# Eight-core decoder step: x tiles of 512, attention output per head, reordered conv blocks, norm over eight banks, and reciprocal square roots as exp(-0.5 ln(v+eps))

## The chip, the cores and the metric

The kernel runs on 8 cores of one Trainium2 chip, each with the same program on its own data. A core has five engines with a queue each: TensorE (PE, its weight loads PEld), VectorE (DVE), ScalarE (ACT), GpSimd (POOL) and SyncE (SP), which here only issues DMAs. Every engine works its queue in order; an instruction that waits for a semaphore holds up all that stand behind it on that engine. The metric is the device time of the slowest core in microseconds.

## The reference

One inference step of a two-layer decoder, 2048 channels wide, for 8 prompts of 2048 tokens and 128 sample sequences of 4 tokens. Layer 0 is attention in three head groups of different dilation, layer 1 a causal Conformer convolution; a squared-ReLU MLP follows each.

```python
# layer 0
h = rms_norm(x, attn_norm);  q, k, v = h @ w_qkv          # 9216 columns
o = merge over 3 groups of softmax(q k^T + alibi) v       # 8 heads x 128 per group
x = x + o @ w_o                                           # 1024 -> 2048
x = x + square(relu(rms_norm(x, mlp_norm[0]) @ w_up[0])) @ w_down[0]
# layer 1
a, b = split(rms_norm(x, conv_norm) @ w_pw1 + b_pw1);  u = a * sigmoid(b)
z = depthwise_conv31([history, u]) + b_dw
x = x + silu(layer_norm(z)) @ w_pw2 + b_pw2
x = x + square(relu(rms_norm(x, mlp_norm[1]) @ w_up[1])) @ w_down[1]
y = rms_norm(x, final_norm)
# rms_norm: x * rsqrt(mean(x*x) + 1e-6) * g;  layer_norm: with rsqrt(var + 1e-5)
```

Outputs are y for both parts, the new key/value rows and the new conv states.

## The kernel before, in words

Each core takes one prompt (2048 tokens) and 16 sample sequences (64 tokens). Activations lie transposed, channels on the 128 partitions (16 blocks j of 128) and tokens along the row, in one hand-divided SBUF arena; PSUM is 8 banks of 512 f32. Python emits the instructions; the order of emission is the order of each engine's queue, and a bookkeeping class adds the semaphore waits that readers and writers of a region need. The helpers `mm` (L259), `act` (L267), `pool_add` (L889), `dve_stt` (L892) and `dve_tt` (L895) record nearly all operations, so most lines in the profile are theirs.

**Prologue.** x comes in 8 tiles of 256 tokens and one of 64 (`x_load`, L385, on SP, four quarters of four channel blocks). `x_norm` (L387 to L408) squares the quarters on ACT, sums them on POOL (L399) into one of two buffers, adds over partitions by four f32 matmuls with a matrix of constants, takes the square root on ACT and the reciprocal on DVE (L404), and makes sixteen products on DVE (L406) into hT. Two such tiles feed six qkv groups of 16 matmuls.

**Attention.** 24 units (8 head slots, 3 groups) with the projections of the next unit in between; weights stream through POOL's queue. The merged output of a head slot goes to DRAM as oTd (L646).

**Two passes** of 1024 tokens (the second has the 64 sample tokens too), each of: the output projection wo (L963 to L1000), MLP 0 (`do_mlp`, L1003), conv, layer norm with pw2, MLP 1 with the output y. Weight slabs lie in a ring of three, filled by DMAs on POOL's queue; a pw1 slab (L762) is two DMAs, and the second waits until the first has landed. oTd is loaded twice, for either half of the output columns, by `load_oT` (L957, SP), which reads it as one region. After each residual sum `prep` (L911) writes x times the norm's gain to hT (DVE, L915), squares x (ACT) and adds the square (POOL); `stats` (L926) sums over partitions and makes the reciprocal root (L931).

**Conv**, 16 blocks j: `pw1_mm`/`pw1_ev` project a tile and gate it (sigmoid on ACT, product on DVE into ub, the convolution's input u); `u_fin` transposes u in 32x32 blocks (L1165 to L1171); `bd_expand` copies four quarters of block-diagonal conv weights, loaded from bdb (L1103), half on DVE (L1109) and half on ACT; `conv_mm` multiplies 64 times by views of the transposed u that step through columns 32 apart; `z_fin` transposes the result back to z (L1185, L1187), adds the bias (ACT), squares z (ACT) and adds z and its square to two sums (POOL). Block j's projection is emitted ahead of block j-1's conv. **Layer norm and pw2** follow: each channel block is normalised over all tokens at once, the first four output blocks of two tiles take eight PSUM banks.

## Time and profile before

| | us |
|---|---|
| runs | 6742.81, 6748.72, 7642.29; median 6748.72 |
| profiled execution | 6723.38, span 6721.8 on core 7 (cores: 6692.7 to 6721.8) |
| mean granted TensorE clock | 0.943 to 0.946 of full speed on all cores |
| PE busy | 6016.9, 90% of the span |
| DVE, ACT, POOL busy | 2437.3 (36%), 1294.7 (19%), 878.7 (13%) |
| PE's share of the chain of waits that ended last | 80% |

The run of 7642.29 is a disturbed one. TensorE's busy share is a mean over stages that differ much, so the stages are read one by one: a stage's busy time beside its length tells how much TensorE idles there, and the timeline of the stage tells for whom it waits.

### The profile page before, as it was taken

What the parts mean: (1) busy time and instruction counts of PE and PEld (TensorE: products, weight loads), DVE (VectorE), ACT (ScalarE), POOL (GpSimd) and SP (SyncE); (2) the same over time, 40 slices, a digit from 0 to 9 for tenths busy, and PEclk for the clock granted to TensorE, in tenths of its full rate; (3) what the DMA queues carried; (4) which work ended last, traced back from release to release, by engine and by line L of the source; (5) the groups of instructions that cost most, each with busy time, mean ns of one, the idle gap of its engine ahead of it and who ended that gap; (6) DMA issues with size and microseconds to landing.
All of it is one profiled execution on the core that took longest, in us unless ns stands there. A gap on an engine that the chain in (4) does not pass through costs nothing.

```text
span 6721.8 us, 98092 instructions; the slowest of 8 cores (6692.7 to 6721.8 us)
## 1 busy us (share of the span) xinstructions
PE 6016.9 (90%) x36980; PEld 2972.3 (44%) x36980; DVE 2437.3 (36%) x3891; ACT 1294.7 (19%) x2247; POOL 878.7 (13%) x884
## 2 busy tenths in 40 slices
PE   3499999993999998979999996999997887999997
PEld 1255555541444443434444443444444543444443
DVE  3322222221423234454323235333325566333234
ACT  1132222221110102442010112011013333110102
POOL 2100000000200003222000023000003223000002
PEclk7699999996999999989999998999998878999998
DMA  4276666659444446545545456444435444445453
GB/s 107 42 138 116 120 114 114 114 105 174 76 77 80 76 76 115 78 88 93 80 74 77 76 108 136 70 69 76 75 65 115 68 76 91 69 72 76 69 70 79
DMA packets 425374, 603.84 MB, mean 90 GB/s; under 512 B 34000, under 2 KB 300624, under 8 KB 421520
## 3 DMA queue, kind: packets, MB, share of 16 engines
q0 software_dynamic: 317952, 453.34, 44.0%
q1 hardware_dynamic: 106960, 144.22, 7.1%
q8 instruction: 304, 4.98, 0.3%
q14 instruction: 158, 1.29, 0.1%
HBM read 987.53 MB, written 75.09 MB: 158 GB/s over the span
## 4 chain that ended last, share of the span: by engine, by line
PE 80%; DMA 6%; DVE 6%; issue 2%; POOL 2%; ACT 2%; SPq 1%; DVEq 0%; ACTq 0%; POOLq 0%
PE ps L259 79%; ACT arena L267 2%; DVE arena L895 2%; POOL arena L889 2%; DMA arena<-wpw 1%; DMA kv2p<-arena 1%; DVE arena L406 1%; DMA arena<-bdb 1%; SPq L909 1%; DVE arena L1109 1%; DMA arena<-wo 0%; DMA arena<-oTd 0%; POOL arena L399 0%; DMA arena<-xpT 0%; PE ps L263 0%
## 5 line engine op out<-in xcount | busy, mean ns | idle before, releaser
L259 PE MATMUL ps<-arena 128*128 128x512 bf16 (+7 forms) x36572 | 5999.5, 326 | 672.4 <-POOL arena L399 125.3
L259 PEld LDWEIGHTS ps<-arena 128*128 128x128 bf16 (+1 forms) x36572 | 2945.9, 100 | 3700.0 <-issue 855.6
L267 ACT ACTIVATE arena<-arena 128x512 bf16<-128x512 f32 (+8 forms) x1518 | 937.9, 623 | 4208.9 <-PE ps L259 1813.8
L895 DVE TENSOR_TENSOR arena<-arena,ps 128x512 f32<-128x512 f32 (+1 forms) x1360 | 798.9, 593 | 1094.3 <-PE ps L259 1087.4
L892 DVE SCALAR_TENSOR_TENSOR arena<-ps,arena 128x512 f32<-128x512 f32 (+1 forms) x725 | 434.4, 603 | 1493.7 <-PE ps L259 1492.6
L889 POOL TENSOR_TENSOR arena<-arena 128x512 f32<-128x512 f32 (+2 forms) x458 | 511.8, 1128 | 747.9 <-ACT arena L267 632.4
L267 ACT ACTIVATE arena<-ps 128x512 bf16<-128x512 f32 (+8 forms) x621 | 309.6, 525 | 931.4 <-PE ps L259 693.6
L278 DVE CAST arena<-ps 128x512 bf16<-128x512 f32 (+1 forms) x210 | 133.0, 633 | 752.7 <-ACT arena L267 337.4
L744 POOL DMA_DIRECT2D arena<-wup x64 | 73.5, 1149 | 1542.0 <-PE ps L259 1542.0
L752 POOL DMA_DIRECT2D arena<-wdown x64 | 56.1, 876 | 1642.9 <-PE ps L259 1642.9
L1109 DVE COPY arena<-arena 32x512 bf16<-32x512 bf16 x256 | 115.6, 451 | 211.9 <-DMA arena<-bdb 197.3
L892 DVE SCALAR_TENSOR_TENSOR arena<-arena 128x512 bf16<-128x512 f32 (+3 forms) x176 | 116.4, 683 | 165.6 <-DMA convpT<-arena 69.1
L915 DVE TENSOR_SCALAR arena<-arena 128x512 bf16<-128x512 f32 (+1 forms) x240 | 159.5, 664 | 27.7 <-DVE arena L895 1.9
L593 DVE TENSOR_TENSOR arena<-arena,ps 128x512 f32<-128x512 f32 x128 | 129.5, 1059 | 6.7 <-PE ps L259 6.7
L568 DVE TENSOR_TENSOR arena<-arena 128x512 bf16<-128x512 bf16 (+1 forms) x160 | 65.1, 407 | 174.9 <-ACT arena L267 170.2
L483 POOL DMA_DIRECT2D arena<-ck x72 | 38.1, 529 | 504.1 <-PE ps L259 501.8
L895 DVE TENSOR_TENSOR arena<-ps,arena 128x512 f32<-128x512 f32 x165 | 92.4, 592 | 20.5 <-PE ps L259 19.0
L406 DVE SCALAR_TENSOR_TENSOR arena<-arena 128x256 bf16<-128x256 f32 (+1 forms) x144 | 89.5, 621 | 15.4 <-DVE arena L404 0.5
L399 POOL TENSOR_TENSOR arena<-arena 128x1024 f32<-128x1024 f32 (+1 forms) x27 | 59.1, 2188 | 235.3 <-ACT arena L267 235.3
L895 DVE TENSOR_TENSOR arena<-arena 128x1024 f32<-128x1024 f32 (+1 forms) x56 | 79.9, 1471 | 2.5
L931 DVE RECIPROCAL arena<-arena 128x512 f32<-128x512 f32 (+1 forms) x20 | 55.3, 2781 | 60.1 <-ACT arena L267 60.1
L762 POOL DMA_DIRECT2D arena<-wpw x32 | 37.0, 1156 | 301.4 <-DMA arena<-wpw 172.4
(46 smaller groups left out, 441.1 us busy)
## 6 DMA issues: line engine op xcount, KB each, us to landing
arena<-wup POOLq DMA_DIRECT2D x64, 2048.0 KB, 18.0
arena<-wdown POOLq DMA_DIRECT2D x64, 2048.0 KB, 13.6
...
```

The source lines that it names most:

```text
L259: return P.op("tensor", lambda h: h.matmul(out, lhsT=lhsT, rhs=rhs, start=start, stop=stop, **kw), reads=reads, writes=writes, pe_accum=acc)
L267: return P.op("scalar", lambda h: h.activation(out=out, in_=in_, func=func, **kw), reads=reads, writes=writes)
L278: return dve(lambda h: h.tensor_copy(out=out, in_=in_), reads, writes)
L406: dve(lambda h, j=j: h.scalar_tensor_tensor(out=hTa[:, j, t0:t0 + tn], in0=xst[b][:, j, :tn], scalar=cv[:, CV_GAT + j:CV_GAT + j + 1], in1 ...
L593: dve(lambda h, av=av, bv=bv: h.tensor_tensor(out=av, in0=av, in1=bv, op=ALU.add), [bres[bk], r_], [r_])
L744: P.dma("gpsimd", lambda h: h.dma_start(out=wv, in_=wup[i][:, s * 512:(s + 1) * 512].rearrange("(kc p) n -> p kc n", p=128)), slabsem[si], ...
L889: P.op("gpsimd", lambda h: h.tensor_tensor(out=out, in0=out, in1=in_, op=ALU.add), reads=reads, writes=writes)
L892: dve(lambda h: h.scalar_tensor_tensor(out=out, in0=in0, scalar=scalar, in1=in1, op0=op0, op1=op1), reads, writes)
L895: dve(lambda h: h.tensor_tensor(out=out, in0=in0, in1=in1, op=op), reads, writes)
L909: P.dma("sync", lambda h: h.dma_start(out=xres[:, j, t0:t0 + tn], in_=src), s_xl[j][ti], writes=[r_x[j][ti]])
L915: dve(lambda h: h.tensor_scalar(out=hT[:, j, t0:t0 + tn], in0=xv, scalar1=cv[:, g + j:g + j + 1], scalar2=None, op0=ALU.mult), [r_x[j][ti] ...
L1109: dve(lambda h, dst=dst, src=src: h.tensor_copy(out=dst, in_=src), [r_bst[b]], [r_bd[q]])
```

## The change

1. Prologue: x tiles of 512 tokens, two buffers, one tile ahead; the Squares of the next tile are emitted before a tile's qkv groups, its norm matmuls and products behind the third group; qkv groups use six banks there.
2. All reciprocal square roots are ln and exp on ACT.
3. oTd is read per head: seven heads, then the eighth; in pass 0 its load is issued on ACT's queue, and the second copy in SBUF is made by ACT from the first.
4. The gain in `prep` is applied on ACT ahead of the Square.
5. y units are emitted one by one behind down units; the last tiles run in the order 2, 0, 1; the end waits on one engine only.
6. Conv: ub is zeroed on POOL; block-diagonal loads are issued two quarters ahead; u is transposed into one buffer and copied by ACT, so that the conv's columns are contiguous (32, in pass 1 now 64 with gaps instead of 48); `z_fin` is split in `z_a` (transposes, bias) and `z_b` (squares, sums), and `z_b` is emitted behind `bd_expand`.
7. Layer norm goes by tile: the first tile alone over eight banks (eight output blocks), the others between evictions.

```diff
+    def rsqrt_eps(out, in_, epsv, eps, reads, writes):
+        act(out, in_, AF.Ln, reads + [r_const], writes, bias=epsv)
+        act(out, out, AF.Exp, writes, writes, scale=-0.5)
...
+    TT5 = [(0, 512), (512, 512), (1024, 512), (1536, 512), (2048, NS)]
+    r_hT = [[reg(f"hT{j}_{i}", O_HA + j * 1056, 1056) for j in range(16)] for i in range(5)]
...
+    def x_sq(i, q):
+        t0, tn = TT5[i]
+        b = i % 2
+        av, sv = acc4[:, :, :tn], sqx[:, :, :tn]
+        xv = xst[b][q][:, :, :tn]
+        if q == 0:
+            act(av, xv, AF.Square, [r_xs[b][q]], [r_acc4])
+        else:
+            act(sv, xv, AF.Square, [r_xs[b][q]], [r_sqx])
+            P.op("gpsimd", lambda h: h.tensor_tensor(out=av, in0=av, in1=sv, op=ALU.add), reads=[r_sqx, r_acc4], writes=[r_acc4])
...
+            mm(banks[bk][:, :tn], onesd, acc4[:, q, :tn], q == 0, q == 3, [r_const, r_acc4], [bres[bk]], acc=(q > 0))
+        rsqrt_eps(rsA[:, :tn], banks[bk][:, :tn], epsr, RMS_EPS, [bres[bk]], [r_rsA])
...
+    w_load(0)
     x_load(0)
-    w_load(0)
     x_load(1)
-    w_load(1)
-    x_load(2)
+    for q in range(4):
+        x_sq(0, q)
+        if q == 1:
+            w_load(1)
     x_norm(0)
     for ti in range(5):
-        for i in ([8] if ti == 4 else [2 * ti, 2 * ti + 1]):
-            if i > 0:
-                x_norm(i)
-            if i + 3 < 9:
-                x_load(i + 3)
+        if ti + 1 < 5:
+            for q in range(4):
+                x_sq(ti + 1, q)
+        n = 0
         for u in range(2):
             for w in range(3):
                 qkv_group(u, w, ti)
-    regs_x = r_acc4 + [r_sqx]
-    inherit([r for w in r_qkv[2] for r in w], regs_x)
-    late_b = [r for rr in r_xs[1:] for r in rr] + r_rsA
-    inherit(r_Vn + r_Pb + r_Pf + r_E + [r_num, r_den] + r_oTst + [r_tab, r_Pfs, r_Vsn, r_Pfn, r_Pbn, r_rds] + r_Pbs, late_b)
-    for w in range(2):
-        for i in range(3):
-            inherit([r_cr[i][w]], r_xs[0])
+                n += 1
+                if n == 3 and ti + 1 < 5:
+                    x_norm(ti + 1)
+                    if ti + 2 < 5:
+                        x_load(ti + 2)
...
-                dve(lambda h: h.tensor_scalar(out=hT[:, j, t0:t0 + tn], in0=xv, scalar1=cv[:, g + j:g + j + 1], scalar2=None, op0=ALU.mult),
-                    [r_x[j][ti], r_const], [r_h[j][ti]])
+                act(hT[:, j, t0:t0 + tn], xv, AF.Copy, [r_x[j][ti], r_const], [r_h[j][ti]], scale=cv[:, g + j:g + j + 1])
...
+        def load_oT(ps_, eng):
+            inherit(r_oT2[0] + r_oT7[0], [r for j in range(8, 16) for r in r_h[j]])
+            for s0, s1, rr, ss in ((0, 7, r_oT2, s_oTl), (7, 8, r_oT7, s_oT7)):
+                for ti, (t0, tn) in enumerate([(0, 512), (512, 512), (1024, NS)][:2 + ps_]):
+                    P.dma(eng, lambda h, ti=ti, t0=t0, tn=tn, s0=s0, s1=s1: h.dma_start(
+                        out=oTl[0][ti][:, s0:s1, :], in_=oTd.rearrange("p (s t) -> p s t", s=8)[:, s0:s1, ps_ * 1024 + t0:ps_ * 1024 + t0 + tn]),
+                        ss[ti], reads=r_oTd[s0:s1], writes=[rr[0][ti]])
...
-            load_oT(0)
-        load_oT(1)
+            load_oT(0, "scalar")
...
+                if d2 == 0 and n == 4:
+                    inherit(r_oT2[1] + r_oT7[1], r_a[0] + r_a[1])
+                    for t in range(nt):
+                        act(oTl[1][t], oTl[0][t], AF.Copy, [r_oT2[0][t], r_oT7[0][t]], [r_oT2[1][t], r_oT7[1][t]])
...
+                olast = [2, 0, 1] if (ps_ == 1 and gnext is None) else order
...
+                            if j >= 2:
+                                for _ in range(2 if j < 4 else 1):
+                                    if ys_todo:
+                                        y_unit(*ys_todo.pop(0))
...
+                bst_load(4 * j + q + 2)
+
+        def ub_zero(j):
+            ui = j % 2
+            z = ub[ui][:, 0:32] if ps_ == 0 else ub[ui][:, 1056:1568]
+            P.op("gpsimd", lambda h: h.memset(z, 0.0), writes=[r_ub[ui]])
...
-                dve(lambda h: h.transpose(out=uTc[:, 0:1536], in_=ub[ui][:, 32:1568]), [r_ub[ui]], [r_uT])
-                dve(lambda h: h.transpose(out=uTp[:, 0:1024], in_=ub[ui][:, 0:1024]), [r_ub[ui]], [r_uT])
-                dve(lambda h: h.transpose(out=uTp[:, 1024:1536], in_=hist), [r_hist], [r_uT])
+                dve(lambda h: h.transpose(out=uR[:, 0:1056], in_=ub[ui][:, 0:1056]), [r_ub[ui]], [r_uT])
+                dve(lambda h: h.transpose(out=uRb[:, 34::2, :], in_=blk(ub[ui][:, 1056:1568])), [r_ub[ui]], [r_uT])
+                dve(lambda h: h.transpose(out=uRb[:, 33::2, :], in_=blk(hist)), [r_hist], [r_uT])
...
+            act(uA[ui], uRb.rearrange("p a c -> p c a"), AF.Copy, [r_uT], [r_ub[ui]])
...
                 conv_mm(j - 1)
-                z_fin(j - 1)
+                z_a(j - 1)
+                if j + 1 < 16:
+                    ub_zero(j + 1)
             u_fin(j)
             bd_expand(j)
+            if j >= 1:
+                z_b(j - 1)
         conv_mm(15)
-        z_fin(15)
+        z_a(15)
+        z_b(15)
...
+        w2 = [slab_take(), slab_take()]
+        bk0 = [next_bank(ALLB) for _ in range(8)]
+        for k in range(16):
+            ln_apply(k, 0)
+            for j in range(8):
+                wv, si = w2[j // 4]
+                jj = j % 4
+                mm(banks[bk0[j]], wv[:, k, jj * 128:(jj + 1) * 128], sT[k][:, 0:512], k == 0, k == 15,
+                   [slabres[si], r_s[k][0]], [bres[bk0[j]]], acc=(k > 0))
...
+        for j in range(8):
+            pw2_ev(j, 0, bk0[j])
+            for _ in range(nt - 1):
+                ln_apply(*todo.pop(0))```

How this moves instructions: first **ACT, one conv block of pass 1**. `32x16x32` is a copy of block-diagonal weights; the 512-wide rows that wait for gpsimd or for ACT itself are Squares, those that wait for vector alone the sigmoids. Before:

```order
L267 ACTIVATE arena<-arena 128x64 [waits evector_2,dpark2_91]
L267 ACTIVATE arena<-arena 128x1024
L267 ACTIVATE arena<-arena 128x512 [waits escalar_3,egpsimd_4] x2
L267 ACTIVATE arena<-arena 128x64 [waits escalar_3,egpsimd_4]
L267 ACTIVATE arena<-arena 32x16x32 [waits dbd0_109,evector_2]
```

and with the change:

```order
L268 ACTIVATE arena<-arena 128x64 [waits evector_2,dpark6_91]
L268 ACTIVATE arena<-arena 128x1024
L268 ACTIVATE arena<-arena 128x2080 [waits evector_2]
L268 ACTIVATE arena<-arena 32x16x32 [waits dbd0_105,evector_2]
L268 ACTIVATE arena<-arena 32x16x32 [waits escalar_3]
L268 ACTIVATE arena<-arena 32x16x32 [waits dbd1_106,evector_2]
L268 ACTIVATE arena<-arena 32x16x32 [waits escalar_3]
L268 ACTIVATE arena<-arena 32x16x32 [waits dbd0_105,evector_2]
L268 ACTIVATE arena<-arena 32x16x32 [waits escalar_3]
L268 ACTIVATE arena<-arena 32x16x32 [waits dbd1_106,evector_2]
L268 ACTIVATE arena<-arena 32x16x32 [waits escalar_3]
L268 ACTIVATE arena<-arena 128x512 [waits egpsimd_4]
L268 ACTIVATE arena<-arena 128x512 [waits escalar_3,egpsimd_4]
L268 ACTIVATE arena<-arena 128x64 [waits escalar_3,egpsimd_4]
L268 ACTIVATE arena<-arena 128x512 [waits evector_2] x2
```

The Squares have moved from ahead of the eight copies to behind them, and a copy of 128x2080 that waits for VectorE's transposes stands ahead of the eight.

**POOL, at the start of conv in pass 1.** `wpw1` is a half of a pw1 slab, `sconvT` the conv history. Before:

```order
L762 DMA arena<-wpw1 128x16x256 [waits dslab0_7,etensor_121]
L762 DMA arena<-wpw1 128x16x256 [waits dslab0_7]
L1090 MEMSET arena 128x2048 x4
L1160 DMA arena<-sconvT 128x512 [waits evector_2,egpsimd_4,dy0_105,dbd0_109,dbd1_110,dy1_106,dy2_107,dy3_108]
L1160 DMA arena<-sconvT 128x512 [waits dhist_111,evector_2]
```

and with the change:

```order
L772 DMA arena<-wpw1 128x16x256 [waits dslab0_7,etensor_117]
L772 DMA arena<-wpw1 128x16x256 [waits dslab0_7]
L1102 MEMSET arena 128x2048 x4
L1134 MEMSET arena 128x512 [waits egpsimd_4,evector_2,dy0_101,dbd0_105,dbd1_106,dy1_102,dy2_103,dy3_104]
L1134 MEMSET arena 128x512
```

The zeroing of the two u buffers, which the first products into them must wait for, now stands on POOL's queue behind a slab's second half and four memsets.

**ACT in the prologue**, from a tile's first Square to the next tile's; rows of `arena<-ps` without `arena` behind them are copies of qkv groups. With the change:

```order
L268 ACTIVATE arena<-arena 128x2048 [waits dxs0_0_10,egpsimd_4]
L268 ACTIVATE arena<-arena 128x2048 [waits dxs0_1_11]
L268 ACTIVATE arena<-arena 128x2048 [waits dxs0_2_12,escalar_3,egpsimd_4]
L268 ACTIVATE arena<-arena 128x2048 [waits dxs0_3_13,escalar_3,egpsimd_4]
L268 ACTIVATE arena<-ps 128x512 [waits etensor_1] x2
L268 ACTIVATE arena<-ps,arena 128x512 [waits evector_2,etensor_1]
L268 ACTIVATE arena<-arena 128x512 [waits escalar_3]
L268 ACTIVATE arena<-ps 128x4x128 [waits etensor_1]
L268 ACTIVATE arena<-arena 128x2048 [waits dxs1_0_14,egpsimd_4]
```

Logarithm and exponential stand between the second and the third copy, and the next tile's first Square behind the third.

## Rows read from the trace of the kernel before

**Rows 1.** Busy time by stretch: length, engines' busy us (instructions), clock, DMA share, GB/s.
```profile
0.00:312.00 312.00, 128.79 (x552) 66.19 (x552) 113.29 (x173) 49.41 (x69) 61.43 (x35) 0.75 0.27 69
...
1573.00:1670.00 97.00, 0.07 (x1) 0.11 (x2) 2.99 (x3) 0.00 (x0) 3.76 (x4) 0.50 1.02 202
...
2646.00:2980.00 334.00, 291.23 (x2020) 160.56 (x2021) 147.00 (x275) 147.56 (x214) 98.91 (x79) 0.89 0.52 82
...
5130.00:5550.00 420.00, 350.58 (x2498) 206.83 (x2497) 246.68 (x399) 156.03 (x255) 112.52 (x119) 0.80 0.46 73
5550.00:5690.00 140.00, 99.67 (x593) 47.35 (x594) 92.24 (x111) 47.35 (x66) 47.92 (x42) 0.84 0.42 94
```

**Rows 2.** Timeline, TensorE in the prologue: start, us, instruction, idle before and its releaser.
```profile
74.24 23.28 PE L259 MATMUL ps<-arena 128*128 128x512 bf16 x96 [12.33 <-DVE arena L406]
...
139.13 23.26 PE L259 MATMUL ps<-arena 128*128 128x512 bf16 x96 [12.44 <-DVE arena L406]
```

**Rows 3.** Timeline, prologue: ACT, POOL and VectorE.
```profile
34.51 1.06 ACT L267 ACTIVATE arena<-arena 128x1024 f32<-128x1024 f32 x1 [2.58 <-POOL arena L399]
35.77 2.34 POOL L399 TENSOR_TENSOR arena<-arena 128x1024 f32<-128x1024 f32 x1 [1.35 <-ACT arena L267]
...
47.95 15.06 DVE L406 SCALAR_TENSOR_TENSOR arena<-arena 128x256 bf16<-128x256 f32 x16
```

**Rows 4.** Timeline, end of attention: POOL's weight slab, TensorE.
```profile
1635.47 0.88 POOL L735 DMA_DIRECT2D arena<-wo  x1 [53.91 <-issue]
...
1669.92 10.37 PE L259 MATMUL ps<-arena 128*128 128x512 bf16 x40 [97.95 <-DMA arena<-oTd]
```

**Rows 5.** Timeline, change of pass: TensorE.
```profile
4093.25 6.99 PE L259 MATMUL ps<-arena 128*128 128x512 bf16 x24 [36.81 <-DVE arena L895]
```

**Rows 6.** Timeline, one long conv block of pass 0.
```profile
2842.84 1.24 DVE L1185 STREAM_TRANSPOSE arena<-ps 128x1024 f32<-128x1024 f32 x1
...
2849.42 1.14 POOL L762 DMA_DIRECT2D arena<-wpw  x1 [9.21 <-DMA arena<-wpw]
...
2860.73 1.37 DVE L1109 COPY arena<-arena 32x512 bf16<-32x512 bf16 x4 [14.16 <-DMA arena<-bdb]
...
2868.00 1.24 DVE L1185 STREAM_TRANSPOSE arena<-ps 128x1024 f32<-128x1024 f32 x1
```

**Rows 7.** Groups by form, 5130 to 5550: busy us, mean ns, idle before, releasers.
```profile
L259 PE MATMUL ps<-arena 128*128 128x48 bf16 x992 | 85.7, 260 | 14.9 <-DVE arena L1109 14.9
L267 ACT ACTIVATE arena<-arena 32x512 bf16<-32x512 bf16 x125 | 78.4, 627 | 58.1 <-DVE arena L1109 51.5
...
L267 ACT ACTIVATE arena<-arena 128x512 f32<-128x512 f32 x64 | 43.0, 677 | 47.8 <-DVE arena L895 23.3 <-POOL arena L889 21.8 <-ACT arena L267 0.3
...
L259 PE MATMUL ps<-arena 128*128 128x64 bf16 x512 | 24.7, 216 | 54.4 <-DVE arena L895 54.4
...
L267 ACT ACTIVATE arena<-arena 128x1024 f32<-128x1024 f32 x15 | 17.0, 1135 | 0.0
L267 ACT ACTIVATE arena<-arena 128x64 f32<-128x64 f32 x47 | 14.9, 318 | 152.2 <-DVE arena L1168 96.4 <-POOL arena L889 26.6 <-DVE arena L895 19.9
```

**Rows 8.** Timeline, one conv block of pass 1: VectorE.
```profile
5227.87 1.25 DVE L1185 STREAM_TRANSPOSE arena<-ps 128x1024 f32<-128x1024 f32 x1 [0.18 <-PE ps L259]
...
5233.98 4.06 DVE L1109 COPY arena<-arena 32x512 bf16<-32x512 bf16 x4
...
5242.74 1.29 DVE L895 TENSOR_TENSOR arena<-ps,arena 128x512 f32<-128x512 f32 x2
...
5250.90 1.25 DVE L1185 STREAM_TRANSPOSE arena<-ps 128x1024 f32<-128x1024 f32 x1 [0.18 <-PE ps L259]
```

**Rows 9.** DMA issues, 5130 to 5550: count, KB each, median us to landing.
```profile
arena<-bdb SPq DMA_DIRECT2D x64, 128.0 KB, 2.7
```

**Rows 10.** Timeline, the end: TensorE's last wait, VectorE's reciprocal.
```profile
6692.12 2.05 PE L259 MATMUL ps<-arena 128*128 128x512 f32 x2 [19.21 <-POOL arena L889]
...
6695.06 3.35 DVE L931 RECIPROCAL arena<-arena 128x512 f32<-128x512 f32 x1 [6.29 <-ACT arena L267]
```

More of the change, by code:

```diff
@@ new lines, in build_program @@
+    o_xq = [[o_xa + q * 2048 for q in range(4)], [o_ring, o_ring + 2048, o_ring + 4096, o_xa + 8192]]
+    o_acc4 = o_xa + 10240
+    o_rsA = o_acc4 + 4096
+    assert o_rsA + 512 <= ARENA_WORDS
+    xst = [[f32v(o, 2048).rearrange("p (j t) -> p j t", j=4) for o in oo] for oo in o_xq]
+    r_xs = [[reg(f"xs{b}_{q}", o, 2048) for q, o in enumerate(oo)] for b, oo in enumerate(o_xq)]
+    s_xs = [[P.dsem(f"xs{b}_{q}") for q in range(4)] for b in range(2)]
+    acc4 = f32v(o_acc4, 2048).rearrange("p (j t) -> p j t", j=4)
@@ L456, in build_program @@
     BQ, BS, BN, BD, BT, BA = [0, 1], [2, 3], 4, 5, 6, 7
+    bq = [[0, 1, 2, 3, 4, 5]]
     s_bdc = P.dsem("bdc")
     r_bdb = Res("bdb")
-    r_oTd = Res("oTd")
+    r_oTd = [Res(f"oTd{i}") for i in range(NH)]
     cnt = dict(sq=0, rt=0, y=0, bst=0, kv=0, pb=0, ps=0)
@@ L877, in build_program @@
     s_cst = [P.dsem("cst0"), P.dsem("cst1")]
-    s_oTl = [[P.dsem(f"oTl{i}_{t}") for t in range(3)] for i in range(2)]
+    s_oTl = [P.dsem(f"oTl{t}") for t in range(3)]
     s_co = P.dsem("convh")
@@ L882, in build_program @@
     late = []
+    r_oT7 = [[Res(f"oT7{i}_{t}") for t in range(3)] for i in range(2)]
+    s_oT7 = [P.dsem(f"oT7_{t}") for t in range(3)]
     def run_late():
@@ L1048, in do_mlp @@
                 if gnext is None and ps_ == 0:
-                    load_oT(0, 1)
-                ys_todo = [(j, t) for t in order[:-1] for j in range(16)]
-                for ti in order:
+                    load_oT(1, "sync")
+                olast = [2, 0, 1] if (ps_ == 1 and gnext is None) else order
+                ys_todo = []
+                done = []
+                for oi, ti in enumerate(olast):
                     for hf in range(2):
@@ new lines, in run_pass, with pw2_unit @@
+        bk0 = [next_bank(ALLB) for _ in range(8)]
[6 more added lines that the diff above has]
+                   [slabres[si], r_s[k][0]], [bres[bk0[j]]], acc=(k > 0))
+        def pw2_unit(w_, j, ti):
+            wv, si = w_
+            t0, tn = tiles[ti]
+            jj = j % 4
+            bk = next_bank(ALLB)
+            for k in range(16):
+                mm(banks[bk][:, :tn], wv[:, k, jj * 128:(jj + 1) * 128], sT[k][:, t0:t0 + tn], k == 0, k == 15,
+                   [slabres[si], r_s[k][ti]], [bres[bk]], acc=(k > 0))
+            pw2_ev(j, ti, bk)
@@ new lines, in run_pass @@
+        todo = [(k, t) for k in range(16) for t in range(1, nt)]
+        for j in range(8):
+            pw2_ev(j, 0, bk0[j])
+            for _ in range(nt - 1):
+                ln_apply(*todo.pop(0))
+        w2.append(slab_take())
+        for jj in range(4):
+            pw2_unit(w2[2], 8 + jj, 0)
+            for _ in range(2 * (nt - 1)):
+                ln_apply(*todo.pop(0))
+        for dsl in range(2):
+            for ti in range(1, nt):
+                for jj in range(4):
+                    pw2_unit(w2[dsl], dsl * 4 + jj, ti)
+            slab_free()
@@ L1292, in run_pass @@
+        for ti in range(1, nt):
+            for jj in range(4):
+                pw2_unit(w2[2], 8 + jj, ti)
+        slab_free()
+        w3 = slab_take()
+        for ti in order:
+            for jj in range(4):
+                pw2_unit(w3, 12 + jj, ti)
+                if ti == 1 and jj == 0:
+                    for t in order[:-1]:
+                        stats(t)
+        slab_free()
         late.append(lambda: stats(1))
```

233 lines of the change are left out of this document (90 added, 143 removed).

## The prediction

> **What bounds the kernel now.** The view by stage comes first [rows 1]. It cuts the span into stretches and sets TensorE's busy time beside their length. Where TensorE has little idle time the change can give nothing, since it shortens hardly any matmul. The places where it idles are these: 0 to 312 us (129 busy of 312), 1573 to 1670 (nothing), the two conv stretches (43 of 334 and 69 of 420 idle), and the norm stretch behind the second of them (40 of 140 idle). So the change is worth what it takes from those places, and each is read from its own timeline, next.
>
> *Prologue.* Two tiles of 256 tokens feed one group of 96 matmuls, and these groups stand 64.9 us apart (74.24 and 139.13), 23.3 us of it work [rows 2]. The rest is one serial chain: a Square of 1.06 us, a POOL add of 2.34 us that must end before the next Square, the norm matmul, a square root, a reciprocal, and sixteen VectorE products, 15.06 us for the sixteen while POOL adds run [rows 3].
>
> *End of attention.* The load of the attention output stands behind 32 x loads on SP's queue, and TensorE waits 97.95 us for it, until 1669.92; POOL waits 53.91 us before its second wo slab [rows 4]. *Pass change:* TensorE waits 36.81 us for VectorE, which first writes the last y tile [rows 5].
>
> *Conv, pass 0.* From the z transpose at 2842.84 to the next at 2868.00 are 25.2 us; in it POOL stands 9.21 us behind a weight slab, its adds come late, ACT's copies behind them too, and VectorE waits 14.16 us for block-diagonal data whose buffer ACT had not freed [rows 6]. *Conv, pass 1.* From 5227.87 to 5250.90 are 23.0 us [rows 8]; the whole stretch gives 420/16 = 26.2 a block.
>
> **The change, part by part** (each sum against the profiled execution, 6723.38 us with a span of 6721.8; the median of the runs, 6748.72, is 25 above it, and the forecast takes the sum off the median).
>
> *A. x tiles of 512.* Per tile: four Squares of 2.0 (twice 1.06, less overhead) and three adds of twice 2.34. Squares two, three and four wait for adds, so the chain is 2 + 2 + 4.7 + 2 + 4.7 + 2 + 4.7 = 22.1 us. Then four norm matmuls, 5 us, and two qkv groups of 23.3/6 = 3.9 each, because ACT's next Squares stand behind a copy of group five: 35.6 us a tile against 64.9. The sixteen products (15.06 us at 256 columns, and at 512 hardly less than 16 x 0.75 = 12) now release one row block each, so a group may start on the first. The first norm needs 2 MB more data, so it ends about 10 us later; the prologue ends near 205 instead of 312: **-107**. If TensorE's groups ran at the lower clock (0.75 is granted on average there) a tile takes 42: -85. If the adds hide better: -120. The logarithm and the exponential replace square root and reciprocal in all stages: where that isn't in a listed wait, matmuls cover it.
>
> *B. Attention output per head, on ACT's queue, copied once by ACT.* The load no longer waits behind 32 loads. The DMA engines are full from 1573 to 1670 (share 1.02, 202 GB/s [rows 1]). If three queues share that evenly, 2 MB of attention output are through when about 6 to 8 MB are, 30 to 40 us on, and the eighth head a little later: a start near 1622, 48 us earlier. Late next are the second half of wo's slab, on POOL, and ACT's copy of 8192 columns (1.135 us per 1024 [rows 7]: 9 us) ahead of the first Squares; I take 14 for both: **-34**, from -15 (transfers nearly as late) to -50.
>
> *C. Pass change.* One y unit behind each down unit instead of the batch, no 3.35 us reciprocal [rows 10], and half the attention traffic. Sixteen products at 0.75 us are 12 us, the wait now is 36.8; I take 22 and the reciprocal: **-19** (-10 to -45). The scaling of hT moves from VectorE to ACT, 0.63 us beside a matmul group of 3.5: nothing, with 20 us of cover; without it ACT would hold 1.3 of every 3.5 us.
>
> *D. Norm over eight banks.* The first matmul needs 512 columns of one tile, not 1088, and no two reciprocals of 3.35 stand before it: 8 to 10 us earlier in each pass. The later tiles' normalisations then stand between evictions, eight at about 2.9 us of VectorE against 13.8 us of matmul, and give much back: **-9** (-25 to +10).
>
> *E. Conv blocks.* Two things go. Block-diagonal copies on VectorE no longer wait for POOL, and conv matmuls read contiguous columns. Two come: an ACT copy of 128x1056 (128x2080 in pass 1), and Squares that now stand on ACT **behind** the eight copies and **ahead** of the next sigmoid. What was beside VectorE's work is now in line with it. Pass 1, from z transpose to z transpose, on ACT: transposes 5.2 us (6.1 now, from 5227.87 to the first copy at 5233.98 [rows 8], and 992 of 3072 columns fall away); copy 2080/1024 x 1.135 = 2.3; eight copies at 0.627 and their gaps 5.4; wait for the loads of the last two quarters, which can be issued only when ACT has copied the first two, about 2 (a landing takes 2.7 [rows 9]); three Squares with their stops for POOL (21.8 + 26.6 us over 16 blocks, 3 each [rows 7]) 5.0; then sigmoid to the next z, as long as now from the end of the sums at 5244.03 to 5250.90 (6.9). With the gaps that is 26.9 against 23.0, +3.9 in each of 16 blocks, +63. The start is later: ub's zeroing on POOL stands behind a slab pair, which holds it 9.21 us [rows 6], and four memsets; I take 9. **+72**; +20 if the loads are there in time and POOL is faster, +110 if the copy costs double. Pass 0 by the same chain: 19.1 us, 20 on average with the slab traffic, against 334/16 = 20.9: -15, and 7 for the start: **-8** (-25 to +15).
>
> For the copy's upper bound: matmuls of 48 strided columns cost 85.7/992 = 0.086 us, of 64 contiguous ones 24.7/512 = 0.048 [rows 7]. The Trainium skill, "SBUF — State Buffer", on its cachelines, says that an access that crosses to a new 16-byte line each time pays a penalty, so that 8 bf16 are the widest free stride; it speaks against ACT's copy, whose reads are 64 bytes apart. It gives no factor for ACT; with the copy doubled pass 1 would come to +109 instead of +72, and the sum to -83, 6666 us; the sum goes by the single price, since a contiguous copy is the nearest row.
>
> *F. End.* The order 2, 0, 1 of the last tiles leaves one y tile instead of a wait of 19.21 us [rows 10] and saves a reciprocal: **-15** (-5 to -20).
>
> Sum: -107 - 34 - 19 - 9 + 72 - 8 - 15 = **-120**: 6748.7 - 120 = **6629 us**, -1.8%. The bounds taken as independent give 62 either way: 6567 to 6691.
>
> **Rivals.**
>
> 1. *ACT does not set the conv period.* If POOL's adds end early, or the copies go faster, TensorE's own work sets it: 351/16 = 21.9 us in pass 1, 291/16 = 18.2 in pass 0. For it: ACT is busy only 156 of 420 us [rows 1]. Against it: the order on its queue is serial, and its idle time lies in waits inside that order. Then E is -69 - 43 + 16 = -96, the sum -280, 6469; half the way there, 6549.
>
> 2. *Conv gets so slow that the whole is slower.* The quarters' loads are issued behind ACT's copies; in pass 0 such a wait lasted 14.16 us beside slab traffic [rows 6]. If half the blocks wait 10 more and the copy doubles, E is +63 + 37 + 80 in pass 1, +75 in pass 0, +16 for the starts: +271 against gains of 184: +87, 6835. It decides from 184/32 = 5.8 us a block.
>
> 3. *x arrives too late.* Half as fast a load stretches the tile to 45 us: A is -70, the sum -83, 6666. For it: POOL, SP and ACT queues share the load at the start. Against it: 69 GB/s on average in that stretch, 202 in 1573 to 1670 [rows 1].
>
> 4. *DMA is full anyway.* The share is 1.02 until 1670, so another queue only reorders the bytes: B is -5, the sum -91, 6658.
>
> **How the numbers follow.** Forecast 0.46, rivals 0.20, 0.08, 0.13, 0.13. Under 2% (135 us: below 6614, above 6884; about what a measurement of this kernel can tell from no change) the forecast's own range puts near half on the fast side, with the first rival all of it: faster 0.42. Slower by over 2% is only the far half of rival 2: 0.04. The rest, 0.54, is within 2%. The range, 6540 to 6705, holds the forecast, rivals 3 and 4, and half of rival 1.
>
> **What would show it.** Prologue: groups of 96 every 35 to 37 us, the sample tile's ending near 205. B: first wo matmul 1622 minus the prologue's gain. Conv pass 1: z transposes 27 to 32 us apart, ACT's Squares directly ahead of the sigmoid, TensorE waiting on VectorE longer than now. The prediction falls if conv periods are shorter than now, if x loads are waited for on ACT in every tile, or if the first wo matmul still waits for the attention output.

## The result and the profile after

The changed kernel takes 6689.36 and 6690.10 us against 6735 to 6749 before: ratio 0.9922, 95% interval 0.9893 to 0.9951. That is 0.8% faster where 1.8% was forecast: near the upper end of the range, and less than half of the forecast change. In many timed runs of these kernels one die (cores 0 to 3, or 4 to 7) ran at a lower clock; such runs are left out of the times, and where the profiled run below is one of them, only the other die's cores are read, and named.

The span went from 6721.8 to 6687.8 us on the slowest core, and from 6707.7 to 6661.1 on the median one. To see where, both traces are cut at the same events on every core: the first transposing matmul of attention, its last one-column matmul, the second pair of statistics matmuls behind each wo, MLP and pw2 stage, and the first and the last of a pass's sixteen z transposes. Medians over the eight cores, us:

| stage | before | after | difference | forecast |
|---|---|---|---|---|
| up to the first attention matmul | 337.7 | 216.5 | -121.2 | A -107 |
| attention | 1230.3 | 1237.9 | +7.6 | 0 |
| wo, pass 0 | 157.7 | 125.5 | -32.3 | B -34 |
| MLP 0, pass 0 | 907.7 | 905.3 | -2.4 | 0 |
| to the first z | 32.5 | 39.7 | +7.2 | E +7 |
| conv, pass 0 | 292.6 | 304.7 | +12.1 | E -15 |
| norm and pw2, pass 0 | 160.8 | 178.5 | +17.7 | D -4 |
| MLP 1, then wo, pass change | 1029.2 | 1020.6 | -8.6 | C -19 |
| MLP 0, pass 1 | 973.2 | 970.7 | -2.5 | 0 |
| to the first z | 44.7 | 52.1 | +7.4 | E +9 |
| conv, pass 1 | 378.2 | 449.3 | +71.2 | E +63 |
| norm and pw2, pass 1 | 178.1 | 190.5 | +12.4 | D -5 |
| MLP 1 and the end | 987.2 | 969.5 | -17.7 | F -15 |

D was forecast as one sum of -9; it is halved here. Three terms hold (A, B, F), the large loss in conv of pass 1 came as forecast, C brought less than half, and two have the wrong sign: the norm over eight banks, and conv of pass 0.

The view by stretch, core 3, with the columns of [rows 1]:

```profile
0.00:212.00 212.00, 115.16 (x520) 50.35 (x520) 67.87 (x101) 48.15 (x54) 70.16 (x33) 0.86 0.47 113
1466.00:1573.00 107.00, 46.89 (x196) 20.05 (x197) 19.22 (x27) 33.22 (x47) 27.78 (x24) 0.69 1.02 196
2501.00:2845.00 344.00, 269.23 (x2018) 131.57 (x2018) 147.53 (x272) 175.17 (x227) 96.40 (x89) 0.88 0.51 80
2845.00:3025.00 180.00, 134.97 (x556) 57.72 (x557) 73.72 (x97) 76.19 (x112) 64.88 (x50) 0.83 0.43 83
5019.00:5526.00 507.00, 326.41 (x2530) 180.26 (x2530) 192.92 (x399) 215.44 (x273) 119.23 (x131) 0.77 0.39 60
5526.00:5718.00 192.00, 142.66 (x817) 66.14 (x818) 90.62 (x149) 90.27 (x168) 70.39 (x69) 0.83 0.41 81
```

In conv of pass 1 (fifth row) TensorE is busy 24 us less than in [rows 1], VectorE 54 less, and ACT 59 more: work has moved to ACT, and the stretch is longer.

**Prologue**, TensorE's timeline, which answers to [rows 2]:

```profile
43.60 5.92 PE L260 MATMUL ps<-arena 128*128 128x512 f32 x8 [43.60 <-POOL arena L404]
...
117.71 27.13 PE L260 MATMUL ps<-arena 128*128 128x512 f32 x104 [9.50 <-POOL arena L404]
154.34 39.89 PE L260 MATMUL ps<-arena 128*128 128x512 f32 x256 [9.50 <-POOL arena L404]
212.12 5.22 PE L260 MATMUL ps<-arena 128*128 128x512 bf16 x16 [17.88 <-DMA arena<-wqh]
```

A tile now takes 36.6 us (117.71 to 154.34; forecast 35.6), with one wait of 9.50 us on POOL in it. The sample tile ends at 194.2 (forecast 205), and the same wait for the next weights follows, as the last line shows: the matmul at 212.12 waited 17.88 us for them.

**End of attention**, ACT's queue and TensorE, against [rows 4]:

```profile
1464.75 32.77 ACTq L964 DMA_DIRECT2D arena<-oTd  x4
1520.17 30.71 PE L260 MATMUL ps<-arena 128*128 128x512 bf16 x128 [54.46 <-DMA arena<-wo]
```

TensorE's wait fell from 97.95 to 54.46 us, and it now ends with a wo slab, not with the attention output.

**Pass change**, VectorE and TensorE, against [rows 5]:

```profile
3947.80 0.75 DVE L903 SCALAR_TENSOR_TENSOR arena<-arena 128x512 f32<-128x512 f32 x1 [7.97 <-DMA ypT<-arena]
...
3977.63 38.00 PE L260 MATMUL ps<-arena 128*128 128x512 bf16 x280 [35.07 <-DVE arena L906]
```

The wait is 35.07 us where it was 36.81: the last tile's sixteen y products are still one batch ahead of wo's sums, and each waits for a y buffer whose store has not landed.

**Conv, pass 1**: groups by form (5060 to 5500), then one block's timeline, against [rows 7] and [rows 8]:

```profile
L260 PE MATMUL ps<-arena 128*128 128x64 bf16 x1440 | 73.9, 233 | 106.2 <-DVE arena L906 106.2
L268 ACT ACTIVATE arena<-arena 32x512 bf16<-32x512 bf16 x115 | 71.9, 625 | 44.1 <-DVE arena L1126 37.3 <-ACT arena L268 0.4
L268 ACT ACTIVATE arena<-arena 128x2080 bf16<-128x2080 bf16 x14 | 52.1, 3718 | 25.5 <-DVE arena L1188 25.5
L268 ACT ACTIVATE arena<-arena 128x512 f32<-128x512 f32 x60 | 40.0, 671 | 47.3 <-DVE arena L906 26.4 <-POOL arena L900 20.6
L1126 DVE COPY arena<-arena 32x512 bf16<-32x512 bf16 x113 | 31.3, 277 | 114.9 <-DMA arena<-bdb 108.5
```

```profile
5196.96 1.25 DVE L1204 STREAM_TRANSPOSE arena<-ps 128x1024 f32<-128x1024 f32 x1 [0.18 <-PE ps L260]
...
5202.73 6.44 ACT L268 ACTIVATE arena<-arena 128x2080 bf16<-128x2080 bf16 x5 [2.15 <-DVE arena L1188]
...
5210.14 0.67 DVE L1126 COPY arena<-arena 32x512 bf16<-32x512 bf16 x2 [6.26 <-DMA arena<-bdb]
...
5215.84 0.63 ACT L268 ACTIVATE arena<-arena 128x512 f32<-128x512 f32 x1 [1.56 <-POOL arena L900]
...
5219.32 0.91 DVE L903 SCALAR_TENSOR_TENSOR arena<-arena 128x512 bf16<-128x512 f32 x1 [5.93 <-ACT arena L268]
...
5225.58 1.25 DVE L1204 STREAM_TRANSPOSE arena<-ps 128x1024 f32<-128x1024 f32 x1 [0.18 <-PE ps L260]
```

Read downwards, this is the forecast chain: z transposes, ACT's copy, the wait for the third quarter of block-diagonal data, Squares with stops for POOL, and only then the sigmoid's product. (The 6.26 us at the third quarter are VectorE's wait; ACT itself waits 1.74 us there, where about 2 was forecast.) From z to z are 28.6 us (23.0 before); the long blocks take 34, and the mean is 29.9 (25.2 before). The copy costs 3.72 us, not 2.3.

**Norm and pw2, pass 0**: TensorE, and one step of ACT and POOL beside it:

```profile
2868.43 45.59 PE L260 MATMUL ps<-arena 128*128 128x512 bf16 x196 [9.92 <-ACT arena L268]
...
2920.89 0.58 PE L260 MATMUL ps<-arena 128*128 128x512 bf16 x1 [5.04 <-ACT arena L268]
2922.73 0.59 PE L260 MATMUL ps<-arena 128*128 128x512 bf16 x1 [1.25 <-ACT arena L268]
...
2937.05 2.65 ACT L268 ACTIVATE arena<-arena 128x512 bf16<-128x512 f32 x4 [2.07 <-POOL arena L900]
...
2939.20 2.48 POOL L900 TENSOR_TENSOR arena<-arena 128x512 f32<-128x512 f32 x2 [2.24 <-ACT arena L268]
```

The first tile works as meant: 45.6 us of solid matmuls. Then TensorE takes tile 1's channel blocks one by one as their Silus come, from 2914 to 2947, and ACT and POOL wait for each other in turns.

### The profile page after: what moved, and what is told of

Read it like the earlier page. It is cut to its first block, busy times and chain, and to the rows that moved or that the text cites. A ratio compares the mean times of both kernels' runs of the same rounds, so it can differ in the third digit from the quotient of the medians.

```text
span 6687.8 us, 97907 instructions; the slowest of 8 cores (6643.1 to 6687.8 us)
## 1 busy us (share of the span) xinstructions
PE 5970.8 (89%) x36948; PEld 2900.5 (43%) x36948; DVE 2152.8 (32%) x3637; ACT 1541.8 (23%) x2580; POOL 898.9 (13%) x912
## 3 DMA queue, kind: packets, MB, share of 16 engines
q14 instruction: 157, 1.29, 0.1%
## 4 chain that ended last, share of the span: by engine, by line
PE 78%; DMA 7%; issue 4%; DVE 4%; POOL 4%; ACT 3%; DVEq 0%; SPq 0%; ACTq 0%; POOLq 0%
PE ps L260 77%; ACT arena L268 3%; POOL arena L900 3%; DMA arena<-bdb 2%; DMA kv2p<-arena 1%; DMA arena<-wo 1%; DMA arena<-wpw 1%; DVE arena L906 1%; POOL arena L404 1%; DMA ypT<-arena 1%; DVE arena L1126 1%; PE ps L264 0%; DVE arena L903 0%; DVE arena L414 0%; DVE arena L1204 0%
## 5 line engine op out<-in xcount | busy, mean ns | idle before, releaser
L260 PE MATMUL ps<-arena 128*128 128x512 bf16 (+7 forms) x36540 | 5954.2, 324 | 693.1 <-DVE arena L906 193.8
L260 PEld LDWEIGHTS ps<-arena 128*128 128x128 bf16 (+1 forms) x36540 | 2874.7, 100 | 3746.5 <-issue 919.0
L268 ACT ACTIVATE arena<-arena 128x512 bf16<-128x512 f32 (+7 forms) x1857 | 1189.7, 663 | 4024.3 <-PE ps L260 1818.9
L906 DVE TENSOR_TENSOR arena<-arena,ps 128x512 f32<-128x512 f32 (+1 forms) x1360 | 798.8, 593 | 1190.8 <-PE ps L260 1183.1
L903 DVE SCALAR_TENSOR_TENSOR arena<-ps,arena 128x512 f32<-128x512 f32 (+1 forms) x725 | 434.8, 604 | 1619.4 <-PE ps L260 1608.9
L900 POOL TENSOR_TENSOR arena<-arena 128x512 f32<-128x512 f32 (+1 forms) x466 | 519.1, 1125 | 737.7 <-ACT arena L268 714.4
L268 ACT ACTIVATE arena<-ps 128x512 bf16<-128x512 f32 (+8 forms) x621 | 308.8, 523 | 851.7 <-PE ps L260 605.6
L762 POOL DMA_DIRECT2D arena<-wdown x64 | 56.1, 876 | 1647.2 <-PE ps L260 1647.2
L903 DVE SCALAR_TENSOR_TENSOR arena<-arena 128x512 f32<-128x512 f32 (+3 forms) x176 | 132.5, 769 | 320.4 <-ACT arena L268 183.8
L1126 DVE COPY arena<-arena 32x512 bf16<-32x512 bf16 x256 | 73.1, 286 | 243.7 <-DMA arena<-bdb 229.2
L906 DVE TENSOR_TENSOR arena<-ps,arena 128x512 f32<-128x512 f32 x165 | 92.1, 589 | 71.2 <-POOL arena L900 49.0
L906 DVE TENSOR_TENSOR arena<-arena 128x512 f32<-128x512 f32 (+1 forms) x144 | 104.1, 754 | 6.7
L414 DVE SCALAR_TENSOR_TENSOR arena<-arena 128x512 bf16<-128x512 f32 (+1 forms) x80 | 58.7, 810 | 83.7 <-ACT arena L268 83.7
L404 POOL TENSOR_TENSOR arena<-arena 128x2048 f32<-128x2048 f32 (+1 forms) x15 | 62.3, 4153 | 110.1 <-ACT arena L268 110.1
L268 ACT ACTIVATE arena<-ps,arena 128x16 bf16<-128x16 f32 (+2 forms) x89 | 32.7, 368 | 185.3 <-PE ps L260 185.2
L772 POOL DMA_DIRECT2D arena<-wpw x32 | 37.2, 1163 | 260.4 <-PE ps L260 146.1
L491 POOL DMA_DIRECT2D arena<-cv x72 | 38.2, 530 | 249.6 <-PE ps L260 249.6
## 6 DMA issues: line engine op xcount, KB each, us to landing
arena<-wqh POOLq DMA_DIRECT2D x24, 1536.0 KB, 14.9
```

What stands on the lines that cost most here:

```text
L260: return P.op("tensor", lambda h: h.matmul(out, lhsT=lhsT, rhs=rhs, start=start, stop=stop, **kw), reads=reads, writes=writes, pe_accum=acc)
L268: return P.op("scalar", lambda h: h.activation(out=out, in_=in_, func=func, **kw), reads=reads, writes=writes)
L404: P.op("gpsimd", lambda h: h.tensor_tensor(out=av, in0=av, in1=sv, op=ALU.add), reads=[r_sqx, r_acc4], writes=[r_acc4])
L491: P.dma("gpsimd", lambda h, src=src, w=w: h.dma_start(out=cring[i][w], in_=src), s_cr[i][w], writes=[r_cr[i][w]])
L900: P.op("gpsimd", lambda h: h.tensor_tensor(out=out, in0=out, in1=in_, op=ALU.add), reads=reads, writes=writes)
L903: dve(lambda h: h.scalar_tensor_tensor(out=out, in0=in0, scalar=scalar, in1=in1, op0=op0, op1=op1), reads, writes)
```

## The experiments

All are read by the stage table above. From e1 to e7 a kernel is the changed one with the edit shown. The first four:

**e1, no repack copy.**

```diff
+        uV = uR.rearrange("p (a c) -> p c a", c=32)
...
-            act(uA[ui], uRb.rearrange("p a c -> p c a"), AF.Copy, [r_uT], [r_ub[ui]])
...
-                mm(zps[:, c, 0:NB], bdt[c // 8][:, c % 8, 0, :], uA[ui][:, c, 1:NA], ...
+                mm(zps[:, c, 0:NB], bdt[c // 8][:, c % 8, 0, :], uV[:, c, 1:NA], ...
```

> The changed kernel without ACT's repack copy: the conv matmuls read the transposed u in 64-byte steps, as before the change; all else is as changed. The copy takes 3.72 us (128x2080) and 2.00 us (128x1056) in the changed kernel. Theory 1 (the copy lies in ACT's chain that sets the conv period): conv of pass 1 shortens by about 16 x 3.7 = 59 us, pass 0 by 16 x 2.0 = 32. Rival 2 (the loss comes from the Squares being moved ahead of the next sigmoid, and the copy only fills time in which ACT would wait for block-diagonal loads): under 15 us in either pass. Rival 3 (contiguous columns are worth more than the copy costs): conv gets longer, since 64 strided matmuls of 64 columns cost about 0.115 us against 0.05, 4 us a block.

On cores 0 to 3 conv fell from 305.7 to 286.6 in pass 0 (6 under the kernel before) and from 450.0 to 409.4 in pass 1. The copy lies on the chain, but for 19 and 41 us where theory 1 said 32 and 59. It is not all of pass 1's loss. Part of what is missing is what rival 3 named: without the copy TensorE reads in 64-byte steps, and its matmuls of 64 columns take longer (core 2, 5060 to 5440; a third of the row are the sample tile's projections, whose columns are contiguous in both kernels):

```profile
L260 PE MATMUL ps<-arena 128*128 128x64 bf16 x1271 | 114.5, 264 | 51.2 <-DVE arena L906 51.2
```

That is 0.090 us a matmul against 73.9/1440 = 0.051 with the copy; the 64 conv matmuls of one block take 7.2 us against 3.4. So 19 and 41 are net of slower matmuls; rival 3 had the price right and the sign wrong.

**e2, Squares first.**

```diff
                 z_a(j - 1)
+                z_b(j - 1)
...
             bd_expand(j)
-            if j >= 1:
-                z_b(j - 1)
```

> The changed kernel with z_b (Squares and sums) directly behind z_a again, ahead of u_fin and the block-diagonal copies; repack copy kept. Theory 1: ACT's queue is a serial chain in either order; the Squares then fill the 1.7 us that ACT waits for the transposes, but the copy waits for the Squares: pass 1 changes by -25 to +10 us, pass 0 by -10 to +25, because POOL's adds stand behind a weight slab's wait again. Rival 2 (the order is the loss): pass 1 shortens by 50 us or more, back to the 378 us between first and last z transpose that it had before the change.

Pass 1 fell to 424.0 (-25), pass 0 to 299.5 (-5). The order is the smaller half; the rival's 50 is out. Pass 1 lies at the edge of what theory 1 allowed.

**e3, the norm's sums on VectorE.**

```diff
-            if ti == 1 and k % 2 == 1:
-                pool_add(zv, accA[:, t0:t0 + tn], [rx, r_accA[ti]], [rx])
-            else:
-                dve_tt(zv, zv, accA[:, t0:t0 + tn], ALU.add, [rx, r_accA[ti]], [rx])
+            dve_tt(zv, zv, accA[:, t0:t0 + tn], ALU.add, [rx, r_accA[ti]], [rx])
```

> The changed kernel with the layer norm's second sum of tile 1 always on VectorE (half of them are on POOL). After the first eight output blocks TensorE waits about 33 us in pass 0 for Silus of tile 1, one by one; in the trace every pair of them takes 4.72 us, with ACT waiting for POOL in it. Theory 1 (POOL's adds stand between ACT's Squares and Silus): the stretch from the last conv transpose to the end of pw2 shortens by 10 to 20 us in each pass. Rival (VectorE bounds those pairs): under 4 us, or longer, since VectorE gets eight more sums of 0.69 us.

```profile
2927.91 0.59 PE L260 MATMUL ps<-arena 128*128 128x512 bf16 x1 [1.88 <-ACT arena L268]
2929.97 0.59 PE L260 MATMUL ps<-arena 128*128 128x512 bf16 x1 [1.47 <-ACT arena L268]
```

TensorE's timeline: a Silu every 2.1 to 2.5 us instead of two in 4.7 to 7. Norm and pw2 fell by 11.5 us in pass 0, but by 2 in pass 1: the forecast held for the first alone. In pass 1 the rival holds, as VectorE's timeline shows there:

```profile
5601.64 0.75 DVE L903 SCALAR_TENSOR_TENSOR arena<-ps,arena 128x512 f32<-128x512 f32 x1
5602.31 4.83 DVE L906 TENSOR_TENSOR arena<-arena 128x512 f32<-128x512 f32 x8
5607.09 0.75 DVE L903 SCALAR_TENSOR_TENSOR arena<-ps,arena 128x512 f32<-128x512 f32 x1
```

VectorE works without a gap, 5.45 us from one eviction to the next, and ACT waits for it and no longer for POOL; in the changed kernel such a step takes 5.5.

**e4, the gain on VectorE.** The `act(hT..., AF.Copy, scale=...)` of `prep` is the `tensor_scalar` of before again.

> The changed kernel with the norm's gain applied on VectorE again (tensor_scalar) instead of ACT. Theory 1: it is covered nearly everywhere; only the pw2 stretch, where ACT holds Silus behind it, shortens by 3 to 8 us a pass, and the change of pass, where VectorE was the bound, lengthens by 0 to 8. Rival (moving it to ACT is part of what the norm stretch lost, some 28 us in both passes): pw2 shortens by 10 us or more in each pass.

On cores 4 to 7 norm and pw2 took 173.0 in pass 0 (178.7 with the change) and 196.5 in pass 1 (190.3); the pass change stayed within 1 us. So the gain on ACT costs 6 us in pass 0, as theory 1 had it, and saves 6 in pass 1, which neither theory had. Over both passes it is nothing: the rival is out, and the move is not the bulk of what the norm stretch lost.

**e5, both conv edits undone** (e1 and e2 together).

> The changed kernel with both conv edits of ACT undone: no repack copy, and Squares directly behind z_a. Alone, the first took 18.1 and 40.6 us from the conv stretches (pass 0 and 1, first to last z transpose), the second 5 and 25. Theory (both lie in the same serial ACT chain and add): pass 1 near 449 - 41 - 25 = 383, within 10 of the 378 before the change; pass 0 near 282, 10 below the 292.6 before. Rival (each alone already frees the chain and the next wait takes over, the loads of the last two quarters that are issued behind ACT's copies): pass 1 at 400 to 410.

Pass 1: 385.8, so the two add (41 and 25, together 64), and 8 us over the kernel before are left. Pass 0: 292.9, as before the change, where 282 was forecast: there the two don't add, and with the copy gone (e1) the Squares are better behind the block-diagonal copies, by 6 us.

**e6, zeroing on VectorE.**

```diff
-            P.op("gpsimd", lambda h: h.memset(z, 0.0), writes=[r_ub[ui]])
+            dve(lambda h: h.memset(z, 0.0), [], [r_ub[ui]])
```

> The changed kernel with ub's zeroing on VectorE instead of POOL. The stretch from MLP 0's last statistics to the first z transpose is 7.2 and 7.4 us longer than before the change. Theory (the zeroing stands on POOL behind a weight slab's second half and four memsets): that stretch shortens by 5 to 8 us in each pass, the conv stretches themselves by under 5. Rival (the later start comes from the first block's copy on ACT and from Squares): under 2 us.

The way to the first z: 32.7 and 46.3 (-7.0 and -5.8). The zeroing's place on POOL's queue is the later start.

**e7, layer norm by channel block.** The section from the normalisation to the end of pw2 as in the kernel before.

> The changed kernel with the layer norm by channel block over all tokens and four output blocks of two tiles over the eight banks, as before the change; the rest as changed. Theory (the new grouping leaves tile 1's Silus behind evictions, Squares and POOL sums): the stretch from the last z transpose to the end of pw2 falls to 155 in pass 0 and 172 in pass 1, 6 below the 160.8 and 178.1 before the change, since two reciprocals are gone. Rival (the loss lies in the gain's move to ACT or in ACT's logarithm and exponential): it stays above 168 and 184.

157.1 and 169.6: 21 us less than with the change in each pass, and 4 and 8 less than before it. That is more than the whole of the loss in D, so the grouping is its cause. What the 4 and 8 us under the kernel before come from is not shown: e7 still has ln and exp in place of reciprocals, and the gain on ACT. TensorE's timeline of pass 0 there:

```profile
2877.20 6.98 PE L260 MATMUL ps<-arena 128*128 128x512 bf16 x24 [11.96 <-ACT arena L268]
...
2915.92 74.41 PE L260 MATMUL ps<-arena 128*128 128x512 bf16 x344 [1.73 <-ACT arena L268]
```

It works in bursts while the norm lasts, some 39 us, and then without a gap; the eight-bank form had a solid start and paid 33 us later.

**e8, the prologue alone**: the kernel before with x tiles of 512, `x_sq`/`x_norm` one ahead and six banks for qkv, and nothing else.

> The kernel before with the prologue part alone (x tiles of 512, one ahead, six banks, logarithm and exponential there). Theory: the first attention matmul is near 216 us instead of 338, and everything behind it takes as long as before, so the whole gains 115 to 122 us, some 6587. Rival (part of the prologue's gain is given back in attention, which took 7.6 us longer in the changed kernel, because key/value stores and weight loads that the long prologue had hidden now fall into it): attention is 5 to 10 us longer here too, 6595.

```profile
die 0 (median of its cores): 6593.3 us, clock 0.951
die 1 (median of its cores): 6600.3 us, clock 0.950
```

6607.31 us in its one run. The median core takes 6596.6 us, 111 less than the kernel before (115 to 122 forecast) and 65 less than with the whole change. The first attention matmul is at 214.6, and wo of pass 0 takes 161.0, so B's gain of 32 to 36 does not come with the prologue; which of B's parts brings it (the load per head, its queue, ACT's copy) was not tried. Attention took 1238.4 here, which the rival asked for. But in the other kernels with the same prologue and attention it took 1237 to 1246 (e1 to e6), 1231 to 1233 (e7, e9, e10) and 1228 (e11), in the changed kernel's own trace the medians of the two dies lie 11 apart (1244 and 1233), and the kernel before has one trace. So whether these 8 us belong to the edit or to the run stays open.

**e9 and e10, a version from the findings.** e9: no repack copy, Squares late in pass 0 only, zeroing on VectorE, norm by block. e10: e9 with two transposed buffers and 48 columns in pass 1, as before the change.

```diff
-        NB = 32 if ps_ == 0 else 64
-        NA = NB + 1
+        NB = 32 if ps_ == 0 else 48
...
+            cur_v = uTc.rearrange("p (b c) -> p c b", c=32)
+            prev_v = uTp.rearrange("p (b c) -> p c b", c=32)
```

> The changed kernel with what the runs so far speak for: no repack copy, Squares behind the block-diagonal copies in pass 0 only, ub zeroed on VectorE, layer norm by block. If the stage times add (216 to attention, 1239, 126, 905, then 33 + 287 + 157 in pass 0, 908, 112, 970, then 46 + 386 + 170 in pass 1, 948 and 21): 6524 us for the median core, about 6535 for the slowest, 0.969 of the kernel before. If gains overlap (the start of conv and its length through the same POOL and ACT queues): 6545 to 6560.

> The same with the conv's data layout of before the change: 48 columns in pass 1 from two transposed buffers, 64 strided columns no more. Theory (the 7 us a pass-1 conv that is left against before, 385.8 to 378.2, come from 64 strided columns, 4 us more of TensorE a block, partly on the path to the next z): pass 1 falls to 376 to 380, the whole to 6528. Rival (they come from the loads issued two quarters ahead and behind ACT's copies): it stays at 384 to 388.

e9: ratio to the kernel before 0.9716 (0.9688 to 0.9745), median 6545.18. e10: 0.9694 (0.9628 to 0.9759), median 6530.77. On the median core 6520.1 and 6512.4, where adding stages gave 6524 for e9; its slowest core was forecast at about 6535, or at 6545 to 6560 if gains overlap, and the runs, 6541 to 6552, do not decide between the two. Conv of pass 1 is 391.9 and 382.4: with 48 columns from two buffers it is 9.5 us shorter, the size of e5's rest of 8, though 382.4 itself lies between what theory (376 to 380) and rival (384 to 388) asked for, and e11, with the same conv, has 386.4 on cores 0 to 3 where e10 has 383.3. Why e9 has 391.9 where e5 has 385.8 is not shown; zeroing on VectorE alone left this stretch as it was (e6: 450.1 against 449.3).

**e11, y products between wo units**, on top of e10.

```diff
+                for _ in range(2):
+                    if ylate:
+                        ylate.pop(0)()
...
-                    late.append(lambda: y_tile(1))
+                    if ps_ == 0:
+                        late.append(lambda: stats(1))
+                        ylate.extend([lambda jy=jy: y_unit(jy, 1) for jy in range(16)])
+                    else:
+                        late.append(lambda: y_tile(1))
```

> e10 with one more edit at the change of pass: the sixteen y products of pass 0's last tile, which in the changed kernel still stand as one batch on VectorE ahead of wo's first sums (TensorE waits 35.1 us there, VectorE itself up to 8 us a product for a y buffer whose store has not landed), are emitted two behind each wo unit from the fourth on. Theory (the batch, paced by its stores, holds wo's sums and so PSUM): the stretch from MLP 1's last statistics to wo's in pass 1 shortens from 112 by 17 to 28 us, the whole to about 6505. Rival (the x loads of the next pass bound it, since they stand behind the same stores on SP's queue and share the DMA engines): under 8 us, TensorE then waits on x loads for tile 1's sums.

On cores 0 to 3 wo of pass 1 takes 90.4 us against 109.6 in e10 on the same cores, -19; the span is 6491.1 against 6508.1. The one run that counts took 6514.71 us, against 6525.8 to 6535.6 for e10 and 6505 forecast. TensorE at that place, first in e10, then in e11 (core 2):

```profile
3868.24 4.72 PE L260 MATMUL ps<-arena 128*128 128x512 bf16 x21 [0.22 <-issue]
3908.38 11.97 PE L260 MATMUL ps<-arena 128*128 128x512 bf16 x44 [35.42 <-DVE arena L907]
```

```profile
3870.42 16.78 PE L260 MATMUL ps<-arena 128*128 128x512 bf16 x76 [0.16 <-issue]
3892.89 3.57 PE L260 MATMUL ps<-arena 128*128 128x512 bf16 x8 [5.68 <-DVE arena L908]
```

The wait of 35.42 us is gone; one of 5.68 is what shows of the next bound. The batch on VectorE was the cause, not the x loads.

## Why the prediction was wrong, step by step

- **A, right in mechanism, 14 us too small.** 36.6 us a tile against 35.6 worked out (its terms, 22.1, 5 and twice 3.9, add to 34.9). Most of the rest is the first tile: the sample tile ended 11 us before the 205 forecast, and 8 of them were there at the start, since the first norm matmul came at 43.60 (41.95 in the kernel before) and not 10 us later.
- **B, right.** -32 against -34, and the next wait is the wo slab, as said. Its parts were not tried one by one.
- **C, the step failed.** I priced the y batch at its VectorE work plus some waiting, 22 us, and took the change's "one unit behind each down unit" for all of it. The last tile's batch did not move, and its price is the stores' landing: 40 us from 3937 to 3977. The wait itself went from 36.81 to 35.07 us and wo from 114.0 to 112.6; most of the -8.6 lies in MLP 1 (915.2 to 907.9). e11 shows what the step would have brought.
- **D, the step that failed worst: -9, measured +30.** I set 2.9 us of VectorE per eviction beside 13.8 us of matmul and called it "give much back", without following the order on ACT and POOL. Tile 1's Silus stand there behind the evictions' copies and Squares, Squares behind POOL's sums, and POOL's sums are of both kinds. TensorE had only 14 us of other work for a norm that took 50 more. e3 shows POOL's part in pass 0 and VectorE's bound in pass 1, e4 that the gain on ACT costs 6 us in pass 0, e7 the whole.
- **E, pass 1, right: +79 against +72.** The chain on ACT decides, and e1, e2 and e10 give its parts: copy 41 (net of the strided reads that it spares TensorE), order 25, 64 columns instead of 48 from two buffers some 9. Of the copy I took the lower price; the measured one is nearer to the upper.
- **E, pass 0, the base was wrong.** The new period was worked out as 20 on average and is 304.7/15 = 20.3. But I set it against 334/16 = 20.9, a stretch that holds the start as well; between z transposes it was 292.6/15 = 19.5. What I forecast as -15 was the start counted as period. The copy, by the single price 1.17 us, took 2.00. The start (+7) held, and e6 shows the cause.
- **F, right.** -18 against -15. TensorE's last wait, 19.21 us in [rows 10], is 7.30 now; what the order and what ln and exp in place of the reciprocal bring of it was not tried apart:

```profile
6665.17 2.04 PE L260 MATMUL ps<-arena 128*128 128x512 f32 x2 [7.30 <-POOL arena L900]
```

Against the forecast sum of -120 the terms were off by +39 (D), +27 (pass 0), +10 (C), +7 (pass 1), -14 (A) and -3 (F), and attention by +8. None of the rivals happened as a whole: x was in time, DMA let the attention output through, and ACT did set the conv period. Part of rival 2's condition did: the copy took 1.6 times its price, and pass 0 got longer. The forecast with the copy doubled, 6666, put that on pass 1 alone; pass 0's sixteen copies make it 16 x 1.17 = 19 us more, 6685. That this is close to the measured 6689 is luck, with D alone off by 39.

On the copy: the forecast went by a contiguous f32 row, 1.135 us per 1024 columns. Measured are 3.72 us for 2080 and 2.00 for 1056, 1.6 and 1.7 times that. A nearer row stands in the changed kernel's trace, the contiguous bf16 copy of the attention output on ACT (core 3, whole span):

```profile
L268 ACT ACTIVATE arena<-arena 128x4096 bf16<-128x4096 bf16 x4 | 14.2, 3600 | 0.0
```

It costs 0.88 ns a column; the conv's copy, with reads 64 bytes apart, 1.79 and 1.89, about double. TensorE shows the same: 85.7/992 us for 48 strided columns [rows 7] are 1.80 ns a column, 73.9/1440 us for 64 contiguous ones 0.80, at granted clocks of 0.80 and 0.77. The Trainium skill, "SBUF — State Buffer", on its cachelines, says that each access that crosses to a new line pays a penalty. The trace agrees on both engines, by these factors.
